# Up-projections with high and low activations side by side in one 512-column matmul

**Profile.** The page is one execution under the profiler, slowest core; times in us unless marked ns, Lnnn a source line. Parts: engine busy times, 40 slices in busy tenths (PEclk is TensorE's granted clock), DMA queues, the critical chain, the costliest instruction groups (busy, mean ns, idle before and its releaser), DMA issues.

```text
span 1101.8 us, 17463 instructions
## 1 busy us (share of the span) xinstructions
PE 1076.1 (98%) x6920; PEld 956.5 (87%) x6920; DVE 727.5 (66%) x990; ACT 584.7 (53%) x884; POOL 97.1 (9%) x154
## 2 busy tenths in 40 slices
PE   8999999999999999999999999899999999999997
PEld 7767789999998777789999998799899989999996
DVE  6966657787777754477877766756565477555553
ACT  5656755555546646464655546534444466444442
POOL 1302000000000234200000000501000000000000
PEclk9999999999999999999999999989999999999999
DMA  8714325665543542244665554454354346655541
GB/s 297 242 64 138 115 85 184 206 214 189 192 156 140 179 138 77 77 164 156 197 222 198 162 182 166 151 180 153 116 158 149 116 150 210 195 179 200 170 138 39
DMA packets 114644, 177.51 MB, mean 161 GB/s; under 512 B 3419, under 2 KB 85524, under 8 KB 114580
## 3 DMA queue, kind: packets, MB, share of 16 engines
q1 hardware_dynamic: 114004, 175.05, 47.7%
q10 hardware_dynamic: 576, 1.57, 0.4%
HBM read 175.56 MB, written 1.05 MB: 160 GB/s over the span
## 4 chain that ended last, share of the span: by engine, by line
PE 83%; DVE 6%; ACT 4%; POOL 2%; SPq 2%; issue 1%; DMA 1%; ACTq 0%; POOLq 0%; DVEq 0%
PE ps L1794 79%; DVE wlo L1183 3%; ACT whi L674 2%; PE ps L1868 1%; PE ps L2267 1%; POOL scr L576 1%; ACT scr L809 1%; PE ps L1914 1%; POOL xn L604 1%; DMA raw<-in_diff_w_qkv 0%; PE ps L2040 0%; DMA raw<-in_swa_w_qkv 0%; DVE scr L1327 0%; SPq L437 0%; PE ps L2389 0%
## 5 line engine op out<-in xcount | busy, mean ns | idle before, releaser
L1183 DVE TENSOR_TENSOR wlo<-raw,whi 128x2048 fp32r<-128x2048 f32 x150 | 343.5, 2297 | 89.2 <-ACT whi L674 88.0
L1794 PE MATMUL ps<-xhi,whi 128*128 128x256 f32 x1248 | 356.4, 286 | 0.0
L1794 PE MATMUL ps<-xlo,whi 128*128 128x256 f32 x1248 | 354.1, 284 | 0.0
L1794 PE MATMUL ps<-xhi,wlo 128*128 128x256 f32 x1248 | 354.1, 284 | 0.0
L674 ACT ACTIVATE whi<-raw 128x2048 fp32r<-128x2048 f32 x150 | 284.7, 1909 | 60.9 <-PE ps L1794 38.5
L1794 PEld LDWEIGHTS ps<-xhi,whi 128*128 128x128 f32 x1248 | 240.5, 193 | 3.9 <-issue 1.4
L1794 PEld LDWEIGHTS ps<-xlo,whi 128*128 128x128 f32 x1248 | 240.5, 193 | 1.2
L1794 PEld LDWEIGHTS ps<-xhi,wlo 128*128 128x128 f32 x1248 | 240.4, 193 | 0.0
L1794 PE MATMUL ps<-whi,ohi 128*128 128x512 f32 x368 | 125.4, 399 | 0.0
L809 ACT ACTIVATE scr<-scr,cwT 128x256 f32<-128x256 f32 x88 | 48.1, 594 | 142.3 <-DVE scr L1327 142.3
L1794 PE MATMUL ps<-whi,olo 128*128 128x512 f32 x368 | 122.7, 392 | 0.0
(11 more groups left out here) (188 smaller groups left out, 1129.6 us busy)
## 6 DMA issues: line engine op xcount, KB each, us to landing
raw<-in_ffn_w_up SPq DMA_DIRECT2D x44, 1024.0 KB, 5.1
raw<-in_w_in SPq DMA_DIRECT2D x23, 1024.0 KB, 5.3
raw<-in_ffn_w_down SPq DMA_DIRECT2D x22, 1024.0 KB, 5.0
raw<-in_w_mlp_in SPq DMA_DIRECT2D x16, 1024.0 KB, 5.4
raw<-in_w_mlp_out SPq DMA_DIRECT2D x16, 1024.0 KB, 4.9
raw<-in_diff_w_qkv SPq DMA_DIRECT2D x11, 1024.0 KB, 5.4
raw<-in_ple_w_gate SPq DMA_DIRECT2D x8, 1024.0 KB, 4.9
raw<-in_swa_w_qkv SPq DMA_DIRECT2D x6, 1024.0 KB, 5.2
```

Source lines behind the costliest of these rows:

```text
L1183: dve.tensor_tensor(wlo[:, u % RING, :], raw[:, u % RAW, :], whi[:, u % RING, :].bitcast(F32), ALU.subtract).then_inc(lo_ready, 1)
L1794: return pe.matmul(o, l, r, start=start, stop=stop, skip_group_check=True)
```

**Starting point.**

- median of 3: 1103.97 us (1102.04 to 1103.98)
- profiled execution: 1103.54 us, its span 1101.8 us
- TensorE matmuls busy: 1076.1 us, 98% of the span
- TensorE weight loads busy: 956.5 us, 87%
- VectorE busy: 727.5 us, 66%
- ScalarE busy: 584.7 us, 53%
- granted TensorE clock: 0.994 of full speed
- chain of waits that ended last: TensorE 83%, VectorE 6%, ScalarE 4%, GpSimd 2%

**Task.**

```python
# layers 0 and 1 (D_MODEL 1024, D_FF 2816)
h = h + conv_ffn(rms_norm(h, ffn_norm[i]), ffn_w_up[i], ffn_conv_w[i], ffn_conv_b[i], ffn_w_down[i])

def conv_ffn(h, w_up, conv_w, conv_b, w_down):
    """Gated MLP; centred depthwise conv over positions on the up-projection, then SiLU gate."""
    S = h.shape[1]
    u = h @ w_up
    pad = CONV_WIDTH // 2
    up = jnp.pad(u, ((0, 0), (pad, pad), (0, 0)))
    u = sum(up[:, t:t + S] * conv_w[t] for t in range(CONV_WIDTH)) + conv_b
    gate, val = jnp.split(u, 2, axis=-1)
    return (jax.nn.silu(gate) * val) @ w_down

# layer 2 (D_FF_2 = 4096)
h2 = rmsnorm(x, norm_mlp_g[layer])
x = x + jnp.square(jax.nn.relu(h2 @ w_mlp_in[layer])) @ w_mlp_out[layer]
```

**Modification.** The high and low activations, two arrays before, become two halves of one array `xs`, so that for each step `k` they are 512 adjacent columns. In the up-projections of both feed-forwards and of the MLP a matmul with the high weights runs over both halves into one bank of 512 columns, and a second with the low weights adds onto the second half. ScalarE copies the second halves of two banks to SBUF and VectorE adds the first halves to them; scaling or squaring follows from SBUF. The banks and the order of the work at the start of each stage change with it. Other matmuls read `xhi` and `xlo` as views of `xs`.

```diff
--- before.py
+++ after.py
@@ -124,8 +124,7 @@
         wlo = sb("wlo", [P, RING, UNIT], F32R)
         h = sb("h", [P, T, D])
         xn = sb("xn", [P, T, D])
-        xhi = sb("xhi", [P, KD, SEQ], F32R)
-        xlo = sb("xlo", [P, KD, SEQ], F32R)
+        xs = sb("xs", [P, KD, 2, SEQ], F32R)
         ohi = sb("ohi", [P, KD, SEQ], F32R)
         olo = sb("olo", [P, KD, SEQ], F32R)
         phi = sb("phi", [P, 4, SEQ], F32R)
...
@@ -152,6 +151,7 @@
         ps = ctx.enter_context(nc.psum_tensor("ps", [P, 8, HALF], F32))
 
         ident = tab[:, C_ID:C_ID + P]
+        xhi, xlo = xs[:, :, 0, :], xs[:, :, 1, :]
 
         def region(first, size, pattern=None, **kw):
             v = scr[:, first:first + size]
@@ -208,6 +208,7 @@
         sgl = region(2048, 1024, "p (b c) -> p b c", b=2)
         hid = region(3072, 1024, "p (b c) -> p b c", b=2)
         usc = region(4096, 2048, "p (b g c) -> p b g c", b=2, g=2)
+        ulow = region(7168, 1024, "p (g c) -> p g c", g=2)
 
         ga = pp[:, :, :].rearrange("p t (m c) -> p (t m) c", c=SEQ)
         gb = region(0, 2048, "p (m c) -> p m c", c=SEQ)
...
@@ -810,6 +814,12 @@
                                                  ACT.Identity, scale=cwT[:, l, 1, m], bias=cwT[:, l, 3, m])
                         ins.then_inc(mid_ready[l], 1)
 
+                    def low(gv, used):
+
+                        act.wait_ge(weights_used, used)
+                        act.activation(ulow[:, gv, :].rearrange("p (j c) -> p j c", j=2),
+                                       ps[:, 4 + 2 * gv:6 + 2 * gv, SEQ:2 * SEQ], ACT.Copy).then_inc(low_read[l], 1)
+
                     def silu(buf, wait):
                         act.wait_ge(conv_done[l], wait)
                         act.activation(sgl[:, buf, :], cgv[:, buf, 0, :], ACT.Silu).then_inc(silu_ready[l], 1)
@@ -825,6 +835,7 @@
                         ug = u0 + 3 * it - 1 if ug is None else ug
                         for gv in range(2):
                             keep_ahead(ug + gv, i)
+                            low(gv, at(ug + gv + 1, TURN, i))
                             mid(it, gv, buf, i)
                         silu(buf, at(2 * it + 1, 2 * FFN_TURN, i))
                         if after is None:
@@ -834,10 +845,12 @@
                         hidden_hi(buf, at(it + 1, FFN_TURN, i))
 
                     ahead(u0)
+                    low(0, u0 + 1)
                     rms_row(l)
                     preload(2 * l, ACT.Silu)
                     mid(0, 0, 0)
                     ahead(u0 + 1)
+                    low(1, u0 + 2)
                     mid(0, 1, 0)
                     silu(0, 1)
                     hidden_hi(0, 1)
...
@@ -1124,9 +1137,11 @@
 
                     b = it % 3
                     act.wait_ge(weights_used, at(u0 + 2 * it if it else u0 + 1, TURN, i))
-                    act.activation(rel[:, b, :], ps[:, 4 + b, :], ACT.Relu).then_inc(relu_ready, 1)
-                    act.wait_ge(relu_ready, at(it + 1, MLP_TURN, i))
-                    act.activation(ohi[:, 2 * b:2 * b + 2, :].rearrange("p a c -> p (a c)"), rel[:, b, :], ACT.Square)\
+                    bank = 4 + 2 * (it % 2)
+                    act.activation(rel[:, b, :].rearrange("p (j c) -> p j c", j=2), ps[:, bank:bank + 2, SEQ:2 * SEQ],
+                                   ACT.Copy).then_inc(rlow_read, 1)
+                    act.wait_ge(sq_ready, at(it + 1, MLP_TURN, i))
+                    act.activation(ohi[:, 2 * b:2 * b + 2, :].rearrange("p a c -> p (a c)"), rsq[:, b, :], ACT.Copy)\
                         .then_inc(rhi_ready, 1)
 
                 def mlp_iteration(it, i=None):
@@ -1318,15 +1333,21 @@
                 def ffn(l):
                     u0 = U0[f"ffn{l}"]
 
-                    def taps(it, gv, i=None, ug=None):
+                    def sums(it, gv, i=None):
+
+                        scaled_up = usc[:, it % 2, gv, :].rearrange("p (j c) -> p j c", j=2)
+                        dve.wait_ge(low_read[l], at(2 * it + gv + 1, 2 * FFN_TURN, i))
+                        dve.tensor_tensor(scaled_up, ps[:, 4 + 2 * gv:6 + 2 * gv, 0:SEQ],
+                                          ulow[:, gv, :].rearrange("p (j c) -> p j c", j=2), ALU.add).then_inc(summed[l], 1)
+                        if it == 0 and gv == 0:
+                            dve.wait_ge(rB_ready, l + 1)
+                        dve.wait_ge(summed[l], at(2 * it + gv + 1, 2 * FFN_TURN, i))
+                        dve.tensor_tensor(scaled_up, scaled_up, rB[:, :].unsqueeze(1).broadcast_to([P, 2, SEQ]),
+                                          ALU.mult).then_inc(scaled[l], 1)
+
+                    def taps(it, gv, i=None):
 
                         buf = it % 2
-                        bank = 4 + 2 * buf + gv
-                        ug = u0 if ug is None else ug
-                        dve.wait_ge(weights_used, at(ug + gv + 1, TURN, i))
-                        dve.tensor_tensor(usc[:, buf, gv, :].rearrange("p (j c) -> p j c", j=2),
-                                          ps[:, bank, :].rearrange("p (j c) -> p j c", j=2),
-                                          rB[:, :].unsqueeze(1).broadcast_to([P, 2, SEQ]), ALU.mult).then_inc(scaled[l], 1)
                         dve.wait_ge(mid_ready[l], at(2 * it + gv + 1, 2 * FFN_TURN, i))
                         for j in range(2):
                             o = j * SEQ
@@ -1359,17 +1380,19 @@
                         straight = ug is not None
                         ug = ug if straight else u0 + 3 * it - 1
                         for gv in range(2):
+                            sums(it, gv, i)
                             keep_ahead(ug + gv, i)
-                            taps(it, gv, i, ug)
+                            taps(it, gv, i)
                         mult(buf, at(2 * it + 2, 2 * FFN_TURN, i), at(it + 1, FFN_TURN, i))
                         if not straight:
                             keep_ahead(ug + 2, i)
                         hidden_lo(buf, at(it + 1, FFN_TURN, i))
 
                     ahead(u0)
-                    dve.wait_ge(rB_ready, l + 1)
+                    sums(0, 0)
+                    ahead(u0 + 1)
                     taps(0, 0)
-                    ahead(u0 + 1)
+                    sums(0, 1)
                     taps(0, 1)
                     mult(0, 2, 1)
                     hidden_lo(0, 1)
...
@@ -1732,8 +1755,13 @@
                 def square_lo(it, i=None):
 
                     b, n = it % 3, at(it + 1, MLP_TURN, i)
-                    dve.wait_ge(relu_ready, n)
-                    dve.tensor_tensor(rsq[:, b, :], rel[:, b, :], rel[:, b, :], ALU.mult).then_inc(sq_ready, 1)
+                    bank = 4 + 2 * (it % 2)
+                    up = rel[:, b, :].rearrange("p (j c) -> p j c", j=2)
+                    dve.wait_ge(rlow_read, n)
+                    dve.tensor_tensor(up, ps[:, bank:bank + 2, 0:SEQ], up, ALU.add).then_inc(rsum_ready, 1)
+                    dve.wait_ge(rsum_ready, n)
+                    dve.scalar_tensor_tensor(rsq[:, b, :], rel[:, b, :], 0.0, rel[:, b, :], ALU.max, ALU.mult)\
+                        .then_inc(sq_ready, 1)
                     dve.wait_ge(sq_ready, n)
                     dve.wait_ge(rhi_ready, n)
                     dve.tensor_tensor(olo[:, 2 * b:2 * b + 2, :].rearrange("p a c -> p (a c)"), rsq[:, b, :],
@@ -1839,6 +1867,20 @@
                         ins.then_inc(weights_used, 1)
                     elif signal is not None:
                         ins.then_inc(signal, 1)
+
+                def up_half(u, m, bank, xwait=None, i=None, part=range(0, KD)):
+
+                    wh, wl = slot(whi, u, KD), slot(wlo, u, KD)
+                    if m == 0:
+                        pe.wait_ge(*unit_split(u, i))
+                    cols = slice(m * P, (m + 1) * P)
+                    for k in part:
+                        if xwait is not None and m == 0:
+                            pe.wait_ge(xlo_ready, xwait + KD + max(k + 1, 2))
+                        mm(ps[:, bank, :], wh[:, k, cols], xs[:, k, :, :].rearrange("p a c -> p (a c)"), k == 0, False)
+                        ins = mm(ps[:, bank, SEQ:2 * SEQ], wl[:, k, cols], xhi[:, k, :], False, k == KD - 1)
+                    if m == 1 and k == KD - 1:
+                        ins.then_inc(weights_used, 1)
 
                 def row_piece(u, t, b, hi, lo, kk, bank, c0, w, start, stop, k0=0, signal=None, by=1):
 
@@ -2103,15 +2145,15 @@
                 def first_ups(u, n, between=None):
 
 
-                    fm_half(u, 0, xhi, xlo, KD, 4, 2 * KD * n, part=range(0, 4))
+                    up_half(u, 0, 4, 2 * KD * n, part=range(0, 4))
                     norm_T(n, 1, 1)
-                    fm_half(u + 1, 0, xhi, xlo, KD, 5, part=range(0, 4))
-                    fm_half(u, 0, xhi, xlo, KD, 4, 2 * KD * n, part=range(4, KD))
-                    fm_half(u, 1, xhi, xlo, KD, 4)
-                    fm_half(u + 1, 0, xhi, xlo, KD, 5, part=range(4, KD))
```

(30 more changed lines are left out.)

**Estimate beforehand.** The prediction took TensorE to bound the stretches where the change acts. 1103.97 us, less 12.6 for 960 cheaper steps, plus 1 for longer chains at stage starts and ends, gave 1092.4 us, range 1087 to 1101.

**After the run.** Run time stayed within half a per cent, down by 0.21%.

| | before | after |
|---|---|---|
| median of 20 | 1103.13 us (1101.6 to 1104.91) | 1101.13 us (1098.8 to 1102.14) |
| after / before | | 0.9979, interval 0.9972 to 0.9986 |
| profiled execution, its span | 1103.54, 1101.8 us | 1101.45, 1099.7 us |
| TensorE matmuls, weight loads busy | 1076.1, 956.5 us | 1070.3, 904.5 us |
| VectorE, ScalarE busy | 727.5, 584.7 us | 765.0, 608.6 us |

A forecast was written before the change was run, and what follows sets the result against it.

The forecast's parts named there:

- That columns stay and only a fixed part per matmul is saved: Up units of feed-forwards and MLP: each matmul carries about 0.013 us independent of columns; 960 steps save 12.6 us.
- That one 512- and one 256-column matmul take 0.227 + 0.120 us: Each up-unit step: three 256-column matmuls, 0.360 us, become one of 512 and one of 256, 0.347 us.
- That VectorE fits into the iteration and TensorE never waits in the loop: Feed-forward loop: VectorE's work grows from 13.1 to 15.7 us with waits, narrowly fitting TensorE's 16.5 us iteration.
- The forecast's way to a slower kernel: Feed-forward loop: handshakes add 1.8 us, VectorE's 17.5 us sets the pace, kernel about 1112 us; chance of slower 0.09.
- That longer chains at stage starts and ends return about 1 us: Stage starts and ends: longer chains may give back about a microsecond of the saving.

The follow-up runs named there:

- the one with the early sum: Changed kernel with the second up unit's copy and addition ahead of bias pass, taps and split at each feed-forward's start: 1097.16 us, 0.9962 of the kernel before.

**Why the kernel gained 2 us where 11.6 were predicted.**

**Main cause.** The change turns each of 960 steps of three 256-column matmuls (0.360 us) into one of 512 and one of 256 columns. That was to save 12.6 us and to give 1 back. 5.8 of the 12.6 never arose, because TensorE is slower when matmuls of 512 and 256 columns alternate (0.353 us per step, not 0.347). And 4.7 were lost in two waits per feed-forward: a new one at its start (1.34 us), where an up unit needs banks again that are freed late in VectorE's queue, and a longer one at its end (2.10 us for 0.96), where two more additions stand in VectorE's queue ahead of the residual that TensorE waits for.

The account, in us: 12.6 expected from 960 steps; less 5.8 for the alternation (960 x 0.006); less 2.4 for the sum that comes late at the start of each feed-forward (twice 1.34 start to start where 0.12 is the pace); less 2.3 for the stage's end (twice 2.10 in place of 0.96). It leaves 2.1; the medians say 2.0. That it fits so closely is partly luck: the down units behind an up pair also took 5.50 us in place of 5.47, some 0.6 us over both feed-forwards, and stand in no term.

**That columns stay and only a fixed part per matmul is saved: right.** 256 and 512 columns took 0.120 and 0.227 us before, so each matmul carried 0.013 us besides its columns. With the lengths grouped the up pair fell from 11.51 to 11.15 us, 0.011 per step, close to it. 960 weight loads went too (956.5 to 904.5 us busy) and brought nothing beyond that; whether the fixed part is itself due to them was not tested. The Trainium skill, "TensorE: Matmul & The Clock Gate", section "Wait — 56ns, not 53.3ns?", puts the fixed part at about 2.5 ns per matmul. This trace does not agree: its float32r matmuls show 13 ns, and the measurement decides. By the page's figure the removed matmuls would be worth an estimated 2.4 us, which is near the result by chance: the steps in fact saved 0.0069 us each, 6.6 us in all, and waits took most of it back. With the waits at the start taken out and the lengths grouped the kernel took 1094.4 us, 0.9932 of the kernel before, some 7.5 us less.

**That one 512- and one 256-column matmul take 0.227 + 0.120 us: this step failed.** The two durations came from stretches in which all matmuls had one length. In alternation the 512-column one took 0.236 and the 256-column one 0.117. The trace of the kernel before already held a sign: behind the 256-column matmuls of an up unit the first pairs of 512-column ones took 0.47 us, not 0.453. With the same matmuls put in runs of one length the up pair went from 11.29 to 11.15 us and the kernel to 1095.99 (0.9947, against 0.9979). Whether the 256-column matmul adds onto the half just written or the other one changed nothing (1101.51 us, pair 11.29). What in TensorE makes the alternation dear was not settled.

**That VectorE fits into the iteration and TensorE never waits in the loop: right.** The loop shows no wait of TensorE, VectorE idles 2.3 us in each iteration until the first copy is there, and without the sums in the feed-forwards the up pair kept its 11.29 us. The forecast's way to a slower kernel, a loop paced by VectorE, did not occur.

**That longer chains at stage starts and ends return about 1 us: this term was mis-sized, they returned 4.7.** The forecast gave no working for it, and it left out that an up unit now fills two banks, which are wanted again after one iteration and not after two. In the steady iteration VectorE frees them in time. At the start of a feed-forward it had to wait for ScalarE's split, then split, then do four taps before the second unit's addition, which TensorE was already waiting for. With all copies and additions of the feed-forwards left out, 0.91 of the 1.34 us stayed, so the cause is the banks and the order of the queue more than the added operations. With the second unit's copy and addition moved ahead of the split and the taps, the wait disappeared and the kernel took 1097.16 us (0.9962, against 0.9979). At the end there was no slack to begin with: even before, 0.96 us passed from TensorE's last matmul to its next, for VectorE's residual. VectorE works through its queue behind the last up units without waiting for TensorE, so each addition of 0.68 us put there went onto the path. The copies did not, since they were done before VectorE came to the additions. With the last iteration's two additions and copies left out, the wait fell from 2.10 to 0.64 us and the kernel to 1097.29 (0.9957). That it fell below the 0.96 us of before goes with the new order, which puts a split where VectorE had idled 1.16 us for ScalarE's bias pass; this was not tested by itself. The MLP, where the traces show no new wait at either end, kept its whole 1.8 us (188.28 us before, 186.49 after).

**What to carry to other kernels.**

Merging matmuls that read the same weights saves the fixed part of each, not columns; take the pace of the merged pattern from a stretch with the same mix of lengths, and run equal lengths together where the order is free. An operation added to another engine's queue behind TensorE cost nothing in the loop, where that engine had idle time, and its full length at each place where TensorE already waited for that queue: look for such waits in the rows of before, at every stage end, and count them. On an in-order engine, put the operation that frees a bank ahead of the ones that only prepare later work, above all when a change halves the number of results that the banks can hold.

**What the runs showed of the hardware.**

The slow 512-column matmul was not expected. In alternation with 256-column matmuls it took 0.236 us, behind others of 512 it took 0.227, with the same operands. After a run of eight 256-column ones the first 512-column starts lay 0.233, 0.236, 0.228, 0.233 and 0.231 us apart before they settled at 0.227. In the kernel before, the first starts of a down unit behind an up unit's 256-column matmuls lay the same distances apart.

TensorE's clock also differed between profiles of nearly the same program. Ahead of the transposes that lead into the first feed-forward TensorE idles 2.3 us in each. The windows from 140 to 160 us, of the changed kernel and then of the one with the early sum (the third number from the end is the granted clock):

```profile
140.00:150.00 10.00, 7.67 (x37) 6.01 (x36) 6.59 (x9) 4.59 (x7) 0.00 (x0) 0.93 0.51 171
150.00:160.00 10.00, 10.00 (x51) 8.28 (x50) 4.58 (x14) 5.73 (x17) 1.50 (x4) 0.90 0.10 41
```

```profile
140.00:150.00 10.00, 7.67 (x38) 6.12 (x37) 6.99 (x11) 5.78 (x12) 0.00 (x0) 1.00 0.61 211
150.00:160.00 10.00, 10.00 (x58) 8.49 (x58) 5.67 (x15) 6.90 (x13) 2.73 (x6) 1.00 0.00 0
```

A part of the first kernel's stretch ran at the lower level (1.2 GHz of 2.4), the second kernel's all at the higher. The second kernel's profiled execution took 1093.91 us with a mean clock of 0.999, its others 1096 to 1100 at 0.992 to 0.997. So a difference of one or two us between single executions says nothing here, and the waits and starts in the traces carried the reading.
